# A mixture-of-experts layer: normalized rows stored unscaled and scaled after the gather, an eighth down buffer, and the tail reordered

**Profiler page.** The page is one execution under the profiler, slowest core; times in us unless marked ns, Lnnn a source line. Parts: engine busy times, 40 slices in busy tenths (PEclk is TensorE's granted clock), DMA queues, the critical chain, the costliest instruction groups (busy, mean ns, idle before and its releaser), DMA issues.

```text
span 522.9 us, 7935 instructions
## 1 busy us (share of the span) xinstructions
PE 498.9 (95%) x3122; PEld 302.1 (58%) x3122; DVE 238.3 (46%) x562; ACT 155.9 (30%) x320; POOL 119.5 (23%) x174
## 2 busy tenths in 40 slices
PE   5999999999999999899999999999999989899994
PEld 4888886888545445565555555555454555344443
DVE  2178799764444548762222232221121212388545
ACT  1427263223524013212222222221422212343323
POOL 1300057999201002101111131111100120321001
PEclk9999999999999999999999999999999989999998
DMA  8996000400879996799999999999999999790012
GB/s 311 397 340 210 1 1 1 162 11 2 276 280 394 422 384 233 276 399 413 416 420 414 416 411 416 418 413 416 422 414 418 415 417 406 266 372 18 25 41 80
DMA packets 43225, 150.96 MB, mean 289 GB/s; under 512 B 14988, under 2 KB 15628, under 8 KB 34068
## 3 DMA queue, kind: packets, MB, share of 16 engines
q1 hardware_dynamic: 35472, 136.94, 66.5%
q0 software_dynamic: 5216, 8.71, 4.5%
q10 hardware_dynamic: 2500, 4.79, 2.4%
HBM read 143.33 MB, written 18.39 MB: 309 GB/s over the span
## 4 chain that ended last, share of the span: by engine, by line
PE 79%; DMA 10%; DVE 7%; ACT 1%; issue 1%; SPq 0%; POOLq 0%; ACTq 0%; POOL 0%; DVEq 0%
PE PS L1207 17%; PE PS L943 10%; PE PS L1336 9%; PE PS L1228 9%; DMA mem<-in_exp_w_up 8%; PE PS L698 6%; PE PS L727 5%; PE PS L850 5%; PE PS L687 5%; PE PS L1124 3%; DVE mem L1943 1%; DMA choice_rows<-mem,out_last 1%; PE PS L1214 1%; DMA mem<-in_w_a 1%; PE PS L1208 1%
## 5 line engine op out<-in xcount | busy, mean ns | idle before, releaser
L1207 PE MATMUL PS<-mem 128*64 128x256 f32 x512 | 118.9, 386 | 2.1 <-DMA mem<-in_exp_w_up 1.7
L1208 PE MATMUL PS<-mem 128*64 128x256 f32 x512 | 119.0, 386 | 0.0
L1207 PEld LDWEIGHTS PS<-mem 128*64 128x64 f32 x512 | 68.3, 138 | 39.5 <-issue 5.6
L2332 DVE TENSOR_TENSOR mem<-PS,mem 64x256 f32<-64x256 f32 x32 | 13.7, 428 | 121.2 <-ACT mem L1554 121.1
L1208 PEld LDWEIGHTS PS<-mem 128*64 128x64 f32 x512 | 68.3, 138 | 0.0
L1228 PE MATMUL PS<-mem 128*64 128x512 f32 x256 | 62.0, 605 | 1.2 <-ACT mem L1560 0.8
L943 PE MATMUL PS<-mem 128*128 128x512 f32 x128 | 57.5, 599 | 0.0
L1336 PE MATMUL PS<-mem 128*128 128x512 f32 (+1 forms) x144 | 56.1, 547 | 0.0
L727 PE MATMUL PS<-mem 128*128 128x260 f32 x192 | 44.3, 386 | 0.0
L687 PEld LDWEIGHTS PS<-mem 128*128 128x128 f32 (+4 forms) x254 | 30.4, 167 | 22.6 <-issue 17.3
L1336 PEld LDWEIGHTS PS<-mem 128*128 128x128 f32 x144 | 27.0, 190 | 26.3 <-issue 25.5
(11 more groups left out here) (322 smaller groups left out, 633.2 us busy)
## 6 DMA issues: line engine op xcount, KB each, us to landing
mem<-in_exp_w_down SPq DMA_DIRECT2D x32, 1024.0 KB, 19.9
mem<-in_exp_w_gate SPq DMA_DIRECT2D x32, 1024.0 KB, 19.0
mem<-in_exp_w_up SPq DMA_DIRECT2D x32, 1024.0 KB, 21.4
mem<-in_w_out SPq DMA_DIRECT2D x2, 2048.0 KB, 8.4
mem<-choice_rows SPq DMA_DIRECT2D x4, 1024.0 KB, 10.1
mem<-in_ple_gate_w SPq DMA_DIRECT2D x2, 2048.0 KB, 16.7
mem<-in_x_prompt SPq DMA_DIRECT2D x4, 512.0 KB, 14.1
mem<-in_w_v SPq DMA_DIRECT2D x1, 2048.0 KB, 24.7
```

Of the source, the lines that this page charges most:

```text
L1207: pe.matmul(PS[0][0:S, 0:FF], rows_k, gu[slot][:, k, :], start=(k == 0), stop=(k == KT - 1))
L1208: ins = pe.matmul(PS[1][S:2 * S, 0:FF], rows_k, gu[slot][:, KT + k, :], start=(k == 0), stop=(k == KT - 1))
```

**Old kernel.**

- time, median of 3 (lowest to highest): 522.75 us (522.47 to 524.33)
- the profiled execution: time, span: 524.79 us, 522.9 us
- TensorE busy: 498.9 us, 95%
- VectorE, ScalarE, GpSimd busy: 238.3, 155.9, 119.5 us
- moved: 150.96 MB, mean 289 GB/s
- chain that ended last: PE 79%, DMA 10%, DVE 7%

**Reference program.**

```python
def _layer(h, p, ...):
    a = _rmsnorm(h, norm_mix)
    proj = a @ w_in
    ...
    h = h + jnp.concatenate([pool_out, ssd_out], axis=-1) @ w_out
    h = h + _hier_moe(_rmsnorm(h, norm_ffn), ...)
    gate = jax.nn.sigmoid((_rmsnorm(h, norm_ple) @ ple_gate_w + ple_gate_b).astype(jnp.float32))
    h = h + (gate * (p @ ple_proj_w).astype(jnp.float32)).astype(h.dtype)
    return h, new_pool, new_conv, new_ssm

def _hier_moe(u, ...):
    ...
    for g in range(N_EXPERT_GROUPS):
        gate = local_gate * group_mask[:, g:g + 1]
        hg = jnp.einsum('td,edf->tef', t, w_gate[g]).astype(f32)
        hu = jnp.einsum('td,edf->tef', t, w_up[g]).astype(f32)
        act = jax.nn.silu(hg) * hu * gate[:, :, None]
        out = out + jnp.einsum('tef,efd->td', act, w_down[g].astype(f32))
    return out.reshape(n, L, d).astype(u.dtype)
```

**Modification.** The rows before the norm are stored once, by ScalarE's queue, as 1,025 floats: 1,024 features and the row's inverse root, which GpSimd copies beside them. The normalized copy `row`, its store, and SyncE's four stores of `h_rows` are gone. Gathers take 1,025 floats; the first pair is scaled by VectorE in the addition that it already had, every later pair by ScalarE in place (`scale_rows`), and TensorE's transposes wait for that. The room of `row` becomes an eighth down buffer, which holds block 0's down weights alone, so that block 7's are loaded ahead, before the loads that wait for the output product. In the tail, SyncE loads the own rows of three tiles before it waits for the last scatter; tile 0 combines both halves with its choices before the last rows' products are added; and the transposes of the sample rows come after both halves of the first gate product. Renamed semaphores and changes of stride alone are left out below.

```diff
@@ -80,6 +80,8 @@
 def dn_slot(b):
     if b >= HEAD:
         return DN_LOOP[(b - HEAD) % U]
+    if b == 0:
+        return NDN
     return (0, 1, 2, 4, 5, 6, 3)[b % NDN] if b < HEAD - len(DN_LATE) else DN_LATE[b - HEAD + len(DN_LATE)]
 
 
@@ -165,7 +167,7 @@
             return start
 
         R_const = region(NCONST)
-        R_x = region(NT * D)
+        R_x = region(NT * (D + 4))
         R_gu = region(U * GU)
         R_dn = region(2 * DN)
         R_aT = region(KT * TOK)
...
@@ -201,7 +203,8 @@
         ones = const[:, C_ONES:C_ONES + P]
         i2 = const[:, C_I2:C_I2 + NST]
         eps = const[:, C_EPS:C_EPS + 1]
-        h1 = at(R_x, NT, D)
+        hx = at(R_x, NT, D + 4)
+        h1 = hx[:, :, 0:D]
         w_a = at(R_gu, KT, 4 * P)
         w_b = at(R_gu + 4096, KT, DTP + 2 * P)
         w_v = at(R_gu + 8192, KT, PW)
@@ -210,7 +213,7 @@
         rdiag = at(R_dn + 5 * TOK, NT, P)
         rstd_b = at(R_dn + 4 * TOK, TOK)
         gu = [at(r, 2 * KT, FF) for r in (R_xc, R_xc + GU, R_gu, R_gu + GU, R_gu + 2 * GU, R_gu + 3 * GU, R_x)]
-        dn = [at(r, 2, D) for r in (R_dn, R_dn + DN, R_samp + 1024, R_v, R_d3, R_aT, R_aT + 4 * TOK)]
+        dn = [at(r, 2, D) for r in (R_dn, R_dn + DN, R_samp + 1024, R_v, R_d3, R_aT, R_aT + 4 * TOK, R_row)]
         assert R_row - R_xc >= 2 * GU and R_xc - R_aT >= GU + DN
         w_out = at(R_gu + 2 * GU, KT, D)
         aT = at(R_aT, KT, TOK)
...
@@ -373,9 +375,8 @@
         PS = [ctx.enter_context(nc.psum_tensor(f"PS{i}", [P, 512], F32)) for i in range(8)]
 
 
-        u_dram = nc.dram_tensor("u_rows", (TOK, D), F32).ap()
         y_dram = nc.dram_tensor("choice_rows", (2 * TOK, D), F32).ap()
-        h_dram = nc.dram_tensor("h_rows", (SEQ, D), F32).ap()
+        h_dram = nc.dram_tensor("h_rows", (TOK, D + 1), F32).ap()
         w_dram = nc.dram_tensor("choice_weights", (2 * NT * P, 1), F32).ap()
 
 
...
@@ -509,7 +510,7 @@
         ld_x = [sem(f"ld_x{i}") for i in range(NT - 1)]
         ld_w = [sem(f"ld_w{i}") for i in range(2)]
         w_full = [sem(f"w_full{i}") for i in range(NGU)]
-        d_full = [sem(f"d_full{i}") for i in range(NDN)]
+        d_full = [sem(f"d_full{i}") for i in range(NDN)] + [ld_hs_dn0]
         g_full = [sem(f"g_full{i}") for i in range(2)]
         y_written = [sem(f"y_written{i}") for i in range(2)]
         u_stored = [sem(f"u_stored{i}") for i in range(2)]
...
@@ -553,7 +554,9 @@
             sp.dma_start(o["conv_s"][0, :, 0:2, :], a["state_conv"][0, :, 1:3, :]).then_inc(st_shift, 16)
             tl = ORDER[NT - 2]
             assert ORDER[NT - 1] == tl + 1 == 3
-            sp.dma_start(u_dram[tl * P:(tl + 2) * P, :], a["x_prompt"][0, tl * P:(tl + 2) * P, :]).then_inc(st_shift, 16)
+            sp.dma_start(h_dram[tl * P:(tl + 2) * P, :].rearrange("(p r) d -> p (r d)", p=P),
+                         a["x_prompt"][0].rearrange("t d -> (t d)")[0:2 * P * (D + 1)].rearrange("(p c) -> p c", p=P)
+                         ).then_inc(st_shift, 16)
 
             sp.wait_ge(s_pads_sums, 1)
             for k in range(2):
@@ -583,30 +586,22 @@
             load_down(dn_slot(2), bass.ds(2, 1))
             load_down(dn_slot(4), bass.ds(4, 1))
 
-            def store_h(i):
-                t = ORDER[i]
-                sp.wait_ge(s_outp_out, 2 * i + 2)
-                sp.dma_start(h_dram[t * P:(t + 1) * P, :], h1[:, t, :]).then_inc(st_h, 16)
-
-            store_h(0)
-            store_h(1)
             sp.wait_ge(s_gn_part_done, 3)
             load_gate_up(gu_slot(4), bass.ds(4, 1))
             load_down(dn_slot(6), bass.ds(6, 1))
+            load_down(dn_slot(7), bass.ds(7, 1))
             sp.wait_ge(s_uTr_done, 4)
-            sp.wait_ge(s_u_ready, 2)
             sp.wait_ge(st_h, 32)
             load_gate(gu_slot(6), bass.ds(6, 1))
-            store_h(3)
             sp.wait_ge(s_outp_done, 2 * NT)
             load_gate_up(gu_slot(5), bass.ds(5, 1))
+            sp.wait_ge(s_u_ready, NT)
             load_down(dn_slot(5), bass.ds(5, 1))
-            store_h(4)
 
             sp.wait_ge(s_uTr_done, 2 * NT)
-            sp.wait_ge(s_u_ready, NT)
             sp.wait_ge(s_sel_done, 2)
-            sp.wait_ge(st_h, 64)
+            sp.wait_ge(u_stored[0], 16)
+            sp.wait_ge(u_stored[1], 32)
             load_up(gu_slot(6), bass.ds(6, 1))
 
             for b in range(NGU, HEAD):
@@ -620,7 +615,7 @@
                     sp.dma_start(pT, a["pT"]).then_inc(ld_wo1_pp, 16)
                 sp.wait_ge(s_up_done, before(gu_slot, b) + 1)
                 load_gate_up(gu_slot(b), bass.ds(b, 1))
-                if b > NGU:
+                if b > NGU + 1:
                     sp.wait_ge(s_Y_ready, before(dn_slot, b - 1) + 1)
                     load_down(dn_slot(b - 1), bass.ds(b - 1, 1))
             sp.wait_ge(s_Y_ready, before(dn_slot, HEAD - 1) + 1)
...
@@ -656,11 +651,11 @@
             sp.dma_start(bple, a["ple_gate_b"].to_broadcast((P, D))).then_inc(ld_wple[1], 16)
             sp.wait_ge(s_Y_ready, n * U + (HEAD - 1))
             sp.dma_start(w_ple[1], ple_rows[:, :, 512:D]).then_inc(ld_wple[1], 16)
+            for t in TAIL[2:]:
+                load_h(t)
             for q in range(2):
                 sp.wait_ge(y_written[q], n * 16 + (HP // 2) * 16)
             for t in TAIL[1:]:
-                if t < 4:
-                    load_h(t)
                 load_choices(t)
             sp.dma_start(bfin, a["norm_final"].unsqueeze(0).to_broadcast((P, D))).then_inc(wgt_bias, 16)
 
...
@@ -1238,16 +1233,16 @@
                     pleproj(j)
                 if b >= 2:
                     if b % 2 == 0:
-                        pe.wait_ge(g_full[(b // 2 + 1) % 2], 16 * ((b // 2 + 1) // 2 + 1))
+                        pe.wait_ge(s_G0_ready, b // 2 + 1 + 2)
                     pair_rows((b // 2 + 1) % 2, b % 2)
                 if b >= 1:
                     pe.wait_ge(s_actT_ready, b)
-                    pe.wait_ge(d_full[dn_slot(b - 1)], 16 * turn(dn_slot, b - 1))
+                    pe.wait_ge(d_full[dn_slot(b - 1)], 16 * turn(dn_slot, b - 1) + (64 if b == 1 else 0))
                     if b >= 2:
                         pe.wait_ge(s_ysb_free, b - 1)
                     down(dn_slot(b - 1), (b - 1) % 2)
                 if b == 1:
-                    pe.wait_ge(g_full[1], 16)
+                    pe.wait_ge(s_G0_ready, 3)
                     pe.wait_ge(s_lg_out, 2 * NT - 1)
                     pe.wait_ge(s_cnt_taken, 1)
                     pair_rows(1, 0)
@@ -1275,7 +1270,7 @@
                     pe.wait_ge(w_full[s], i * 32 + 32 * (LOOP_GU[s] + 1))
                     gate_up(s, s)
                     if s % 2 == 0:
-                        pe.wait_ge(g_full[(s // 2 + 1) % 2], i * 16 + 16 * ((HP + s // 2 + 1) // 2 + 1))
+                        pe.wait_ge(s_G0_ready, i * 2 + (HP + s // 2 + 1 + 2))
                     pair_rows((s // 2 + 1) % 2, s % 2)
                     if s < U - 1:
                         previous_down(i, s)
@@ -1336,7 +1331,7 @@
                             ins = pe.matmul(PS[4 if q else 2 * (i % 2) + h][:, 0:w], uTr[:, i % 2, k * P:(k + 1) * P],
                                             w_ple[h][:, k, q * w:(q + 1) * w], start=(k == 0), stop=(k == KT - 1))
                         ins.then_inc(s_f_g, 1)
-                    if h == 0 and i + 1 < NT:
+                    if h == (i == 0) and i + 1 < NT:
                         h2_rows(i + 1)
 
             h2_rows(0)
@@ -1520,14 +1515,11 @@
             def store_row(i):
                 t = ORDER[i]
                 R = ROWS[t]
-                act.wait_ge(s_inverse_root, NT + i + 1)
-                if i >= 2:
-                    act.wait_ge(u_stored[i % 2], 16 * (i // 2))
-                A(row[0:R, i % 2, :], h1[0:R, t, :], ACT.Copy, scale=rstd[0:R, 5 + t:6 + t]).then_inc(s_u_ready, 1)
                 act.wait_ge(s_u_ready, i + 1)
                 if i == NT - 2:
                     act.wait_ge(st_shift, 48)
-                act.dma_start(u_dram[t * P:t * P + R, :], row[0:R, i % 2, :]).then_inc(u_stored[i % 2], 16)
+                act.dma_start(h_dram[t * P:t * P + R, :], hx[0:R, t, 0:D + 1]).then_inc(
+                    st_h if i < 2 else u_stored[i > 2], 16)
 
             for i in range(NT):
                 half_square(i, 0)
@@ -1550,6 +1542,11 @@
             step(A(ex4, ex4, ACT.Exp))
             A(e21, e21, ACT.Exp).then_inc(s_rt_b, 1)
 
+            def scale_rows(slot, count):
+
+                act.wait_ge(g_full[slot], count)
+                A(G[:, slot, 0:D], G[:, slot, 0:D], ACT.Copy, scale=G[:, slot, D:D + 1]).then_inc(s_G0_ready, 1)
+
             def silu_gate(s):
                 A(sg[:, s % 2, :], PS[0][0:S, 0:FF], ACT.Silu).then_inc(s_sg_ready, 1)
 
@@ -1577,11 +1574,13 @@
                 if b >= 1:
                     act.wait_ge(s_Y_ready, b)
                     if b == 1:
-                        act.wait_ge(u_stored[0], 48)
-                        act.wait_ge(u_stored[1], 32)
```

(56 more changed lines are left out.)

**Outcome.** Slower: a run takes 0.54% more time than it did.

The changed kernel takes 526.71 us (median of 8 runs, 525.52 to 528.04), the kernel before 523.56 us in the same comparison. The ratio is 1.0054, 95% interval 1.0036 to 1.0072: slower by 3.15 us. The profiled execution has a span of 524.7 us; the one of before had 522.9.

A forecast was written before the change was run, and what follows sets the result against it. Around the expert blocks TensorE was taken to set the pace, the weight stream close behind. Terms -3.2 + 1.2 + 2.6 = +0.6 us gave a forecast of 523.2 us, range 520.3 to 525.8.

The forecast's parts named there:

- The eighth down buffer: Block 30: 1 MB loaded ahead, about 2.5 us, removes TensorE's 1.73 us wait and 1.4 us of low clock: about -3.2 us.
- The late scaling in block 1: Block 1: ScalarE scales the second pair only after the first down product; the scaled copy takes 1.15 us: +1.2 us.
- The tail: Sample rows' transposes follow both gate halves, VectorE combines the next tile after their copy; next gates begin near 474.7: +2.6 us.
- The early start of the first gate product: At the end: the 1.52 us wait before the first gate product nearly goes; two 7.1 us halves run from about 450.6.
- The rows stored once: Stores of rows: those no longer stored twice are transfers that nothing waits for, counted as 0.
- a slower case: Near 526 us if low clock follows TensorE's end gaps and 4,100-byte rows slow gathers until block 30's wait returns; slower 0.21.

The follow-up runs named there:

- run 6: No follow-up run: the words belong to "then run 6 us at a low clock", TensorE's 6 us at granted clock 0.76 after block 30 in the kernel before.

**Why the prediction was wrong.**

I forecast 523.2 us, hardly a change, as a gain of 3.2 us against losses of 1.2 and 2.6 (on the 522.75 us measured before, that sum gives 523.35). It took 526.71, ratio 1.0054 (1.0036 to 1.0072). The main cause is two places where work that TensorE needs was put behind something that it does not need: the scaling of the second pair, about 1.3 us, and the combining of a tile in the tail, about 2.1 us. Both losses were forecast, the second for a part of its cause only; the gain that was to pay for them did not come.

**The eighth down buffer, forecast at -3.2 us: this step failed.** The eighth buffer lets SyncE load 1 MB of block 7's down weights early. I took that to be a lead of 2.5 us that the weight stream keeps until block 30, where TensorE had waited 1.73 us for weights and then run 6 us at a low clock. That holds only while SyncE always has a next load to issue. With block 7's down weights loaded, the next load was block 9's gate weights, and it stood behind the routing tables (a store that waits for them) and behind block 2's use of the same gate and up buffer. SyncE's timeline, first the kernel before, which filled that time with block 7's down load:

```profile
225.94 0.45 SPq L541 DMA_DIRECT2D mem<-in_exp_w_up  x1
227.88 0.38 SPq L549 DMA_DIRECT2D mem<-in_exp_w_down  x1
234.32 0.33 SPq L616 DMA_DIRECT2D choice_weights<-mem  x1
234.69 0.43 SPq L537 DMA_DIRECT2D mem<-in_exp_w_gate  x1
```

and the changed kernel, which issued nothing from 227.3 to 236.0 us:

```profile
226.30 1.04 SPq L542 DMA_DIRECT2D mem<-in_exp_w_up  x1
235.99 0.33 SPq L611 DMA_DIRECT2D choice_weights<-mem  x1
236.36 0.56 SPq L538 DMA_DIRECT2D mem<-in_exp_w_gate  x1
```

The transfers ran dry for 3.8 us: about the 2.5 us won, and 1.3 more because TensorE itself came later. From 240 to 420 us they then ran full in both kernels (a DMA share of 1.01 to 1.03 in every 20 us), so nothing was caught up. Block 30's up weights landed at 428.47 us instead of 427.11; the chain of waits shows their issue and the time to landing, before and after:

```profile
407.73 19.38 DMA mem<-in_exp_w_up
409.69 18.78 DMA mem<-in_exp_w_up
```

TensorE waited 1.22 us for them, and 0.5 us for weights at 360 us, 1.7 in all as before. With the buffer taken out and all else changed the kernel took 526.80 us, those weights landed at 427.80, and the transfers ran dry for only 1.1 us. No gain from the buffer shows. The 1.4 us of low clock at block 30 that I counted with it belonged to the profiled execution of before: that one took 524.79 us against a median of 523.56, and of the profiles of the changed kernel and its six variants only one has a low clock there. In the changed kernel's a low clock stands in the tail instead.

**The late scaling in block 1, forecast at +1.2 us: borne out.** The second pair's rows are scaled by ScalarE only after the first down product. TensorE waits 1.3 us for it, and the next down product starts 1.65 us later than before, 0.34 of which was there already. ScalarE's instructions run in program order, so the scaling stood behind a wait for the down product, and ScalarE was idle for 1.92 us although the rows were there. With the two lines swapped the same copy began at 226.33 instead of 228.23 and the kernel took 524.78 us, ratio 1.0006 (0.9985 to 1.0027). The Trainium skill, "TensorE: Matmul & The Clock Gate", section "Architectural detail: the array is 16× 32×32, not 1× 128×128", says that ScalarE's and VectorE's queues are strictly first in, first out; the trace agrees for ScalarE, by these 1.92 us.

**The tail, forecast at +2.6 us: right in kind, 2.1 us in size, with a part of the cause unseen.** From the last down product to the gates behind the sample rows it takes 29.8 us, before 27.7. VectorE comes to the copy of the sample rows' transposes, which TensorE does only after both halves of the gate product, and combines the next tile after that: gaps of 1.93 and 0.62 us. With the next tile combined before that copy, and the own rows loaded behind the scatter, the tail takes 27.6 us and the kernel 524.24, ratio 1.0018 (1.0000 to 1.0037). Two things in it I had not seen. The own rows, loaded ahead of the scatter, fill the transfers in which the choices come: from 450 to 455 us the DMA share is 1.03, before 0.50, and the sample rows were combined from 461.41 instead of 457.29, where the kernel before has this line:

```profile
457.29 0.74 DVE L2375 SCALAR_TENSOR_TENSOR mem<-mem 8x512 f32<-8x512 f32 x1 [4.56 <-DMA mem<-choice_rows]
```

In three kernels with the own rows ahead of the scatter this step came 15.2 to 17.3 us after the last down product, in four with them behind it 13.3 to 13.6. The Trainium skill, "Trainium Kernel Development and Optimization", section "Key Constraints", says that the transfers of all issuing queues run on the same 16 engines and interleave. The trace agrees: from GpSimd's issue of the last scatter to the first load behind it took 7.3 to 7.7 us with SyncE's own rows ahead, and 6.7 to 6.9 with them behind. So late, VectorE was done with the sample rows at 464.36, just before it could copy them. By my estimate from these rows, its order alone would then have started the next tile at most 0.7 us sooner (465.07 to 464.36): the late choices of the sample rows hold that tile back as well as the copy does. How the 2.1 us divide between the two is not shown, as they were only undone together. The second thing is the clock: the sample gates ran 5.26 us instead of 3.57 at a low one. That hides a wait for VectorE's copies that would have come anyway, so an execution without the eighth buffer, with the same two gaps and the full clock there, was only about 0.5 us better (29.35 us).

**The early start of the first gate product gave nothing that shows.** Tile 0's choices, combined early, do let it start 1.3 us sooner after the last down product (6.2 us instead of 7.5), but the sample rows' choices wait for the last scatter, whatever TensorE does before. With the scaling put first and the rest of the tail as before, early choices took 526.46 us (seven runs of ten over 526, at a low mean clock), late ones 523.62, ratios 1.0028 (0.9997 to 1.0059) and 1.0001 (0.9986 to 1.0015). These intervals overlap, and late choices were not tried in the tail's new order.

**The rows stored once, forecast at 0: borne out within the interval.** With the scaling first and the whole tail as before, the single store, the scaled gathers of 4,100 bytes and the eighth buffer take 523.62 us, within about 0.8 us of the kernel before. I had named a slower case, near 526 us: a low clock behind TensorE's gaps in the tail, and gathers slowed by the longer rows until the wait at block 30 returns. The low clock came in the profiled execution; the wait at block 30 stayed, but for want of a lead, and no cost of the longer rows shows. That its number is near the measured one is luck.

What stays open: undoing the late scaling alone brought back 1.9 us and undoing the tail's alone 2.5 us in the medians (2.5 and 1.9 by the ratios to the kernel before), more together than the 3.15 us lost. The intervals allow it, and the low clock that comes in some executions makes them wide; which executions it strikes was not settled.

**What to carry to other kernels.**

A buffer more helps a stream only if the next load behind it can be issued; look at what that load waits for before counting the bytes as a lead. Before an operation is put behind another one, go down each engine's program in order: what stands behind a wait there that someone else needs sooner? An earlier start ahead of a wait that does not move only moves the idle time, and may bring two gaps closer together.

**What the runs showed of the hardware that I had not expected.**

Small waits of TensorE can cost as much again in clock. With tile 0's choices early and the tail's order of before, TensorE waited 1.60 and 1.03 us, ending 1.4 us apart; the granted clock was then 0.50, or 1.2 GHz, for a window of 5 us, and half a gate product took 9.80 us instead of 7.13. In the kernel before, one wait of about 1.7 us at block 30 was followed by 0.76 for 6 us, while the 1.52 us before the first gate product was followed by the full clock; with 1.42 and 0.83 us some 5 us apart it stayed full too. The waits alone do not decide it: gaps of 1.93 and 0.62 us in the tail were followed by 0.76 for 5 us in the changed kernel's profile and by the full clock in the one without the eighth buffer.
